# Two reorderings in an eight-core decoder step: stores against SBUF copies at the last pass's start, and GpSimd's sample convolution in halves

## The edit

Three things. The final norm's halves are put to other quarters of MR (FY): half 0 into the memory of Y[1] and Y[3], half 1 into that of Y[2] and Y[0], so that ScalarE's write of Y[3] waits for half 0's stores only. SyncE issues half 0's eight stores, waits for the last block of half 1 (RX has been read then), issues the 32 shifted copies, and only then half 1's eight stores. GpSimd's `conv_ffn` of four sample chunks is no longer run in one piece at u % 4 == 0: the part a = 1 is run there and the part a = 0 after the next `fin`, at u % 4 == 1.

```diff
--- before.py
+++ after.py
@@ -269,6 +269,8 @@
             return RX[:, i * WB + o:i * WB + o + n]
 
         BR = (0, 2, 3, 1)
+
+        FY = [[MRf[:, o + i * 512:o + (i + 1) * 512] for o in b for i in range(4)] for b in ((2048, 6144), (4096, 0))]
         VW = (0, 1, 2, 4)
         SQC = (1, 2, 0, 3)
 
@@ -962,7 +964,7 @@
                 for c in range(4):
                     w.wait_ge(*E.at(P, "dg", c))
                     if q == 3:
-                        w.wait_ge(*E.at("d_y", 5))
+                        w.wait_ge(*E.at("d_y0", 5))
                     act.activation(Y[3][:, c, :], flat("dg", c), AF.Identity, scale=ppc(l, "scale_d", c)).then_inc(*E.up(A, "yd", c))
 
 
@@ -1257,7 +1259,7 @@
             def norm_half(A, V, k, h, src, gain):
                 w.wait_ge(*E.at(A, "r", k, h))
                 for c in range(8):
-                    out = HB[:, c, hs(h)] if k < 4 else MRf[:, h * 4096 + c * 512:h * 4096 + (c + 1) * 512]
+                    out = HB[:, c, hs(h)] if k < 4 else FY[h][c]
                     dve.scalar_tensor_tensor(out=out, in0=src(c), scalar=gain(c), in1=STAT[:, hs(h)], op0=ALU.mult, op1=ALU.mult).then_inc(*E.up(V, "h", k, h, c))
 
             def norm_sample(A, V, k, gain):
@@ -1799,7 +1801,7 @@
                     w.wait_ge(*E.at(V, "fc", u, 1))
                     pool.tensor_tensor(out=FIN[:, u, :], in0=W((2 * u) % 4), in1=W((2 * u + 1) % 4), op=ALU.mult).then_inc(*E.up(G, "fin", u))
 
-                def conv_ffn(g):
+                def conv_ffn(g, parts=(1, 0)):
 
                     n = min(4, 22 - 4 * g)
                     w.wait_ge(*E.at(A, "upS", g))
@@ -1808,7 +1810,7 @@
                     base = (g % 2) * 512
                     fw = ppc(l, "ffn_conv_w", 0, 132).rearrange("p (j k) -> p j k", k=3)
                     tmp = KVU[:, 1024:1024 + n * 64].rearrange("p (n s t) -> p n s t", n=n, s=NS)
-                    for a in (1, 0):
+                    for a in parts:
                         j = a * 22 + 4 * g
                         acc = KVU[:, base + a * 256:base + a * 256 + n * 64].rearrange("p (n s t) -> p n s t", n=n, s=NS)
                         for k in range(3):
@@ -1819,7 +1821,8 @@
                                 pool.tensor_tensor(out=acc, in0=acc, in1=tmp, op=ALU.add).then_inc(*E.up(G, "ca", g, a, k))
                                 w.wait_ge(*E.at(G, "ca", g, a, k))
                         pool.tensor_tensor(out=acc, in0=acc, in1=ppc(l, "ffn_conv_b", j, n).unsqueeze(2).unsqueeze(3).broadcast_to([128, n, NS, TS]), op=ALU.add).then_inc(*E.up(G, "cb", g, a))
-                    E.mark(G, "acS", g)
+                        if a == 0:
+                            E.mark(G, "acS", g)
 
                 def fin_sample(g):
                     n = min(4, 22 - 4 * g)
@@ -1834,8 +1837,8 @@
                         feed(q, "ks", u - 3)
                     if u:
                         fin(u - 1)
-                    if p == 1 and u % 4 == 0 and u:
-                        conv_ffn(u // 4 - 1)
+                    if p == 1 and u % 4 < 2 and u > 3:
+                        conv_ffn(u // 4 - 1, (1 - u % 4,))
                     if p == 1 and u % 4 == 2 and u > 6:
                         fin_sample(u // 4 - 2)
                 fin(21)
@@ -1895,11 +1898,14 @@
                 sp.dma_start(out=SQf[:, 512:1536].rearrange("p (a n) -> p a n", a=2), in_=gb_d[l]).then_inc(*E.up("d_gb", q, by=16))
 
 
+                def final_columns(h):
+                    for c in range(8):
+                        w.wait_ge(*E.at(V, "h", 5, h, c))
+                        sp.dma_start(out=o_yp[:, c, h * 512:(h + 1) * 512], in_=FY[h][c]).then_inc(*E.up("d_y" if h else "d_y0", 5, by=16))
+
                 if q == 3:
-                    for h in range(2):
-                        for c in range(8):
-                            w.wait_ge(*E.at(V, "h", 5, h, c))
-                            sp.dma_start(out=o_yp[:, c, h * 512:(h + 1) * 512], in_=MRf[:, h * 4096 + c * 512:h * 4096 + (c + 1) * 512]).then_inc(*E.up("d_y" if h else "d_y0", 5, by=16))
+                    final_columns(0)
+                    w.wait_ge(*E.at(V, "h", 5, 1, 7))
                 elif q:
                     w.wait_ge(*E.at(f"d_xo{q - 1}", "all"))
 
@@ -1913,6 +1919,9 @@
                         for s in range(4):
                             dst = SH[32 * s:32 * s + 32, 8 * i:8 * i + 8, :].rearrange("p (c j) n -> p c j n", c=2)[:, :, j, 0:1052]
                             sp.dma_start(out=dst, in_=U[32 * j:32 * j + 32, 2 * i:2 * i + 2, s:s + 1052]).then_inc(*E.up(f"d_sh{q}_{i}", "in", by=16))
+
+                if q == 3:
+                    final_columns(1)
 
 
                 if p == 0:
```

## What the kernel has to compute

```python
# per layer
a, new_a = causal_dwconv(a_val * jax.nn.sigmoid(a_gate), buf_a, conv_a_w, conv_a_b)   # width 31
...                                   # mixers B, C, D, merge, cross-attention
up, new_f = causal_dwconv(rmsnorm(x, g_ffn) @ w_up, buf_f, ffn_conv_w, ffn_conv_b)      # width 3
fa, fb = jnp.split(up, 2, axis=-1)
x = x + (jax.nn.silu(fa) * fb) @ w_down
# after both layers
y_prompt = rmsnorm(xp, g_final)
y_sample = rmsnorm(xs, g_final)
```

## Baseline

| | |
|---|---|
| median of 3 executions | 2934.18 us (2933.41 to 2982.24) |
| profiled execution, own time | 2933.3 us |
| span of the profiled core | 2931.8 us |
| spans of the 8 cores | 2922.0 to 2931.8 us |
| busy: PE, DVE, ACT, POOL | 94%, 53%, 36%, 22% |
| FFN up stretch of pass 1 (1211.63 to 1382.73 us) | 171.10 us, PE busy 163.40, DVE busy 150.87, granted clock 0.99 |
| the same of pass 3 (2657.35 to 2828.14 us) | 170.79 us, PE busy 163.10, DVE busy 151.29, granted clock 0.99 |
| from 2253.0 to 2279.3 us in pass 3 | PE busy 18.54 of 26.30, granted clock 0.79 |
| between 2200 and 2285 us, from issue to landing | stores o_yp<-MR 21.0, copies RX<-WU 7.5, store o_vp<-SQ 11.5 (medians) |

### Its profile

One profiled execution on the slowest core, in us unless ns is written; L12 is line 12 of the kernel. 1 busy time (PEld: TensorE's weight loads), 2 busy tenths in 40 slices (PEclk: granted clock), 3 DMA queues, 4 the chain that ended last, 5 costly groups with the idle time before them and its releaser, 6 DMA issues.

```text
span 2931.8 us, 44343 instructions; the slowest of 8 cores (2922.0 to 2931.8 us)
## 1 busy us (share of the span) xinstructions
PE 2750.5 (94%) x17052; PEld 1322.5 (45%) x17052; DVE 1568.1 (53%) x1713; ACT 1049.9 (36%) x1677; POOL 633.8 (22%) x761
## 2 busy tenths in 40 slices
PE   7899998999999998999999999889997999989996
PEld 3445544444444444444444455434443444444443
DVE  3854444674364444787257444557535544447952
ACT  3432235443142126444133222644433321364431
POOL 2220000342111000266013100014401100003651
PEclk9999999999999999999999999999999999999998
DMA  9655543687879543445773655338759574333441
GB/s 211 135 121 101 102 79 51 101 144 173 175 119 170 83 71 62 78 65 111 174 174 66 147 98 97 52 64 143 154 93 221 101 158 74 65 80 59 72 88 61
DMA packets 97245, 321.97 MB, mean 110 GB/s; under 512 B 12624, under 2 KB 15184, under 8 KB 96016
## 3 DMA queue, kind: packets, MB, share of 16 engines
q0 software_dynamic: 62064, 225.73, 46.6%
q1 hardware_dynamic: 34976, 93.41, 10.2%
HBM read 497.07 MB, written 30.49 MB: 180 GB/s over the span
## 4 chain that ended last, share of the span: by engine, by line
PE 75%; DVE 10%; issue 4%; POOL 4%; ACT 3%; SPq 2%; DMA 1%; DVEq 0%; POOLq 0%; ACTq 0%
PE PS L335 46%; PE PS L825 10%; PE PS L657 7%; PE PS L342 3%; DVE WU L1288 2%; DVE WU L1291 2%; ACT WU L1100 2%; POOL MR L1800 1%; PE PS L350 1%; PE PS L640 1%; SPq L1915 1%; PE PS L337 1%; DVE HB L1261 1%; POOL KVU L1816 1%; DVE RX L1288 1%
## 5 line engine op out<-in xcount | busy, mean ns | idle before, releaser
L335 PE MATMUL PS<-HB,RING 128*128 128x512 bf16 x6432 | 1482.6, 382 | 47.8 <-DVE WU L1288 21.8
L335 PEld LDWEIGHTS PS<-HB,RING 128*128 128x128 bf16 x6432 | 526.0, 98 | 630.0 <-issue 72.1
L1699 POOL DMA_DIRECT2D RING<-wall x364 | 199.0, 549 | 1841.2 <-PE PS L337 462.5
L1288 DVE SCALAR_TENSOR_TENSOR WU<-PS,PP,WU 128x1023 f32<-128x1023 f32 x352 | 450.2, 1280 | 115.1 <-ACT HF L1182 95.6
L1291 DVE TENSOR_TENSOR WU<-PS,WU 128x1024 f32<-128x1024 f32 (+1 forms) x144 | 176.3, 1224 | 435.4 <-PE PS L335 229.3
L825 PE MATMUL PS<-MR,RING 128*128 128x512 bf16 x1408 | 314.4, 379 | 3.7 <-POOL MR L1800 3.7
L1063 ACT ACTIVATE WU<-PS 128x1024 f32<-128x1024 f32 x128 | 131.0, 1023 | 512.8 <-PE PS L335 256.7
L1291 DVE TENSOR_TENSOR RX<-RX,PS 128x512 f32<-128x512 f32 (+1 forms) x160 | 122.8, 791 | 344.4 <-PE PS L825 123.5
L1177 ACT ACTIVATE WU<-PS,PP 128x1024 f32<-128x1024 f32 x176 | 210.8, 1201 | 253.0 <-POOL MR L1800 105.7
L337 PE MATMUL PS<-HS,RING 128*128 128x64 bf16 x1472 | 284.9, 194 | 0.0
L335 PE MATMUL PS<-MR,RING 128*128 128x512 bf16 x1024 | 246.9, 379 | 0.0
(11 more groups left out here) (244 smaller groups left out, 2497.0 us busy)
## 6 DMA issues: line engine op xcount, KB each, us to landing
RING<-wall POOLq DMA_DIRECT2D x364, 512.0 KB, 6.7
RX<-WU SPq DMA_DIRECT2D x128, 131.5 KB, 10.1
RING<-ckT POOLq DMA_DIRECT2D x32, 512.0 KB, 8.1
RING<-cvN POOLq DMA_DIRECT2D x32, 512.0 KB, 9.0
RX<-xpT SPq DMA_DIRECT2D x16, 512.0 KB, 16.7
xmid<-RX SPq DMA_DIRECT2D x16, 512.0 KB, 6.6
WU<-xmid SPq DMA_DIRECT2D x16, 512.0 KB, 10.3
RX<-xmid SPq DMA_DIRECT2D x16, 512.0 KB, 16.3
```

The costliest lines, as they stand in the source:

```text
L335: ins = pe.matmul(ps[:, h, :], lhs(kc), rhs(kc)[:, hs(h)], start=(kc == 0), stop=(kc == nk - 1))
L1288: return dve.scalar_tensor_tensor(out=out, in0=in0, scalar=scalar, in1=in1, op0=op0, op1=op1)
L1699: pool.dma_start(out=RING[s][:, :], in_=src).then_inc(*E.up(f"w{s}", name, by=16))
```

## Timing with the edit

Run time stayed within half a per cent, down by 0.38%.

The changed kernel takes 2922.31 us (median of 6 executions, 2920.27 us the fastest); its ratio to the kernel before is 0.9962, with a 95% interval of 0.9946 to 0.9978. That is 2934.18 x 0.0038 = 11 us, where 21 us were forecast. Those of the changed kernel took 2920.3 to 2922.7 us (mean of four 2921.6), those of the kernel before, beside them, 2932.3 to 2934.2 (mean of three 2933.3). The profiled execution took 2922.72 us; core 7 is again the slowest, with 2921.2 us.

A forecast was written before the change was run, and what follows sets the result against it. TensorE was taken to bound the kernel, the change acting on its waits: 8 us at the last pass's start plus 13 in the FFN make 21, 2934 - 21 = 2913 us; range 2903 to 2924, about 2940 if slower.

The forecast's parts named there:

- FFN: Passes 1 and 3: with GpSimd's convolution in halves, TensorE's 8.4 and 8.7 us waits shrink; 6.5 us each, 13 in all.
- Stores and copies: Last pass's start: half the stores' issuing leaves the space ahead of the copies; convolution ends at most 9.7 us sooner, 8 counted.
- The give-back: Last pass: half 1's stores precede the store of v, which ScalarE's last square awaits; part of 9.7 us lost, 8 counted.
- The other give-back that was named: Last pass: VectorE's write of Y[2] waits for half 1's stores; no separate size, within the 8 us counted.
- The forecast of a slower kernel: Last pass: half 1's stores eat the 9.7 us; GpSimd's halves collide with VectorE, some 3 us a pass: about 2940 us.
- The case of a larger give-back with VectorE binding: Last pass gives back more than counted and VectorE, busy 151 of 171 us in the FFN, binds: 2924 us.

## Looking back

### Why the prediction was wrong in size and right in direction

The forecast was 21 us, 13 from the sample's convolution in halves and 8 from the stores' order. Measured were 11 us (ratio 0.9962, 0.9946 to 0.9978), and the main cause is the first part alone: with only the convolution split the kernel has a ratio of 0.9936 (0.9906 to 0.9965) and took 2921.1 us in the mean, with only the stores' new order 0.9986 (0.9960 to 1.0011) and 2935.0 us, beside 2935.3 us of the kernel before. The 8 us of the stores' order did not come.

- **FFN: right.** The step was that TensorE's waits for VectorE in passes 1 and 3 (8.4 and 8.7 us) come from GpSimd's product standing late behind a whole sample convolution, 12.1 us after the one before, and that in halves it is no longer late. After the change the products are 7.5 us apart and the waits are 2.6 and 2.9 us: 5.8 + 5.8 = 11.6 us. The two stretches of the FFN as a whole became 14.0 us shorter on the slowest core and 13.4 us in the mean of the cores, where 13 were forecast. One small reading was off: of the five waits in a pass one stands before the first sample convolution. It is the one that is left, and not VectorE's lack of room, for which 2 us a pass had been set aside. The slowest core gained 10.6 us in all, since it came to the first of these stretches 3.3 us later than before, ahead of anything that was changed: that part is chance of the profiled executions.
- **Stores and copies: the step that failed.** The prediction held that the copies' issue limits the convolution, that 9.7 us less of it ahead of them make the convolution end up to 9.7 us sooner, and booked 8 us. It took half of the sixteen stores' 19.33 us of issuing as their price. But the issuing gives way to the transfers: in the kernel before, the stores took 18.7 to 34.5 us of issuing and the 32 copies 41.0 to 26.0, 58.9 to 61.6 us together on every core. With the new order the slowest core's copies began 11.6 us sooner within the pass and took 45.72 us to issue instead of 40.05, so the last was issued 6.0 us sooner. And the price was read on one core, on which half 0's stores happened to land early (VectorE waits 4.6 us for them). On four of the eight cores of the same profile they landed late: VectorE waited 13.4 to 19.5 us, and TensorE 3.8 to 9.9 us in the projection of v, with hardly any wait for copies. The reordering takes nothing from that wait: the slowest core after the change waited 19.3 us. From the pass's first sample-value matmuls to the sum of the convolution's squares the slowest core took 108.2 us before and 107.8 after, though the mean of the cores fell by 3.1 us and core 0, where the stores happened to land early, took only 92.9.
- **The give-back: named, but far too small.** The prediction set 1.7 us against the gain, for half 1's stores standing ahead of the small store of v. With the wait for half 0's stores taken away by another place in memory, the convolution ended 4.9 us sooner in the mean, but six of the eight cores then waited 10.6 to 13.3 us for just that, before a matmul of the spatial gate, behind the small store of v; the stretch's maximum stayed at 108.9 us. With half 1's stores left out as well it fell to 94.6 us, and the kernel took 2904.8 to 2915.9 us. The other give-back that was named, VectorE's write of Y[2] waiting for half 1's stores, showed on no core.
- **Why the stores land late.** Weight loads and SyncE's transfers share the DMA engines. In 10 us in which both queues had work they moved 356 and 369 packets, and the loads' took 83.2% of the engines' time; SyncE's queue got 68 GB/s, against 278 GB/s in 6 us in which another core had few loads (75 packets beside 876). That the engines take the queues in turn, packet by packet, is stated by the Trainium skill, "DMA: Bandwidth & Descriptors", section "Queues, rings and completion order": each engine "round-robins between the queue rows it has work for". The nearly equal counts agree with it, on all eight cores; that a packet of the profile is a packet in this sense no run shows. With the eight loads of the sample's attention values cut to 16 columns, and all stores and copies as in the changed kernel, seven cores had no wait for half 0's stores and the eighth 2.2 us, the stretch took 91.6 us, and the slowest core 2905.7 us instead of 2921.2; the copies' issuing fell to 29.3 to 36.9 us. So this stretch is limited by what SyncE's queue gets beside the loads; a new order inside that queue moves the wait from the copies to the stores and on to the store of v, and the slowest core keeps it.
- **The copies do not delay the stores that stand ahead of them more than half 1's stores did in their place.** With the old order VectorE's wait for half 0's stores was 11.0 and 14.1 us in the mean of the cores of two traces, with the new one 13.4 and 12.7 us.
- **The forecast of a slower kernel** had a right mechanism for the last pass, half 1's stores holding the store of v behind them, but in the changed kernel it cost TensorE 3.3 us at most; it had the wrong one for the FFN: GpSimd's halves cost VectorE no time that reached TensorE. The case of a larger give-back with VectorE binding, 2924 us, came close in number (2934 x 0.9962 = 2923 us) but not in kind: VectorE did not bind, being busy 148.6 of 164.6 us.

Whether a core's stores find a pause between the loads differs from core to core and from run to run; what decides it was not isolated. The lighter loads were lighter on all cores at once, so it is argued and not shown that a core's own loads are what delays its stores. A kernel with the loads moved away from this stretch, and not cut, was not tried.

### What to carry to other kernels

Before a wait is priced, read it on every core: the slowest core after a change may be one whose wait the change doesn't touch, and a maximum over eight cores falls only when every kind of wait falls. A queue is priced by the rate that it gets beside the other queues, not by its issue times: if it is rate-bound, reordering it only chooses who waits. A long job between two deadlines of an engine is worth cutting in two where its length pushes the second deadline past the pace of the bottleneck, as 12.1 us did against a chunk's 7.4.

### What the runs showed of the hardware beyond that

A wait costs more than its length at the convolution: with the split alone, core 0's TensorE sat idle for 5.4 and 9.1 us before its two times 128 matmuls, which took 9.35 and 8.65 us (granted clock 0.73 from 2242.3 to 2270.0 us); in the kernel before core 7's took 9.23 and 9.29 us after 6.55 and 7.72 us of idle time, and its granted clock was 0.79 from 2253.0 to 2279.3 us, a mixture of the 1.2 and the 2.4 GHz level. Without the wait for half 0's stores, core 3 had only 0.75 and 1.32 us of idle time before them (timeline of TensorE), and they took 7.09 us each, at a granted clock of 1.00 from 2240.7 to 2257.0 us:

```profile
2240.71 7.09 PE L527 MATMUL PS<-RX,RING 128*32 128x512 bf16 x128 [0.75 <-DMA RX<-WU]
...
2249.11 7.09 PE L527 MATMUL PS<-RX,RING 128*32 128x512 bf16 x128 [1.32 <-DMA RX<-WU]
```

And VectorE's addition of two columns took from 0.16 to 2.63 us, the long ones where it met a product on GpSimd. Timeline of VectorE on core 7 in the kernel before, where GpSimd's products ran for 2.37 us from 2748.78 and from 2760.89 us:

```profile
2746.49 0.16 DVE L1291 TENSOR_TENSOR WU<-WU,SGM 128x2 f32<-128x2 f32 x1
...
2749.37 2.38 DVE L1291 TENSOR_TENSOR WU<-WU,SGM 128x2 f32<-128x2 f32 x1
...
2757.68 0.28 DVE L1291 TENSOR_TENSOR WU<-WU,SGM 128x2 f32<-128x2 f32 x1
...
2760.64 2.63 DVE L1291 TENSOR_TENSOR WU<-WU,SGM 128x2 f32<-128x2 f32 x1
```

The additions that meet such a product take 2.4 to 2.6 us, the others of this stretch 0.16 to 0.57. The Trainium skill, "GPSIMD Engine Reference", section "1. Specifications", lists GpSimd's SBUF interfaces as shared with VectorE, with contention for VectorE's instructions that have two SBUF inputs; this one has two, and the rows agree.
